# Hybrid decoder step on eight cores: u's products of the first tiles held in PSUM for the shift, w_in's u block loaded earlier, the mask of w_s later, the sample tokens inside the prompt's ff1

### Which function is being tuned?

```python
def layer(x, c, conv_prev, ...):
    mod = jax.nn.silu(c) @ w_ada + b_ada                          # (B, 6*D)
    sh1, sc1, gt1, sh2, sc2, gt2 = [m[:, None, :] for m in jnp.split(mod, N_MOD, axis=-1)]
    h = rmsnorm(x, g_mix) * (1.0 + sc1) + sh1
    p = h @ w_in                                                   # (B, T, D_IN)
    u, v, bg, cg, hin = jnp.split(p, [D_A, 2 * D_A, 2 * D_A + D_B, 2 * D_A + 2 * D_B], axis=-1)
    u = jax.nn.gelu(u)
    v = rmsnorm(jax.nn.gelu(v).reshape(bsz, t, N_HEADS_A, HEAD_DIM_A), g_v.reshape(N_HEADS_A, HEAD_DIM_A))
    a_out = u * chunk_spatial_mix(v, w_s, b_s).reshape(bsz, t, D_A)   # tril(w_s) per head, chunks of 128
    y_conv, new_conv = short_conv(cg * hin, conv_prev, w_conv)
    b_out = bg * y_conv
    mix = jnp.concatenate([a_out, b_out], axis=-1) @ w_out
    x = x + gt1 * mix
    h2 = rmsnorm(x, g_ffn) * (1.0 + sc2) + sh2
    f = jnp.square(jax.nn.relu(h2 @ w_ff1)) @ w_ff2
    x = x + gt2 * f
    return x, v.reshape(bsz, t, D_A), new_conv
# applied to 8 prompts and 128 sample tokens (D_MODEL 1024, D_A = D_B = 512, D_FF 4096); a final rmsnorm follows
```

### What does the change do?

Weight loads: w_in's u block is issued ahead of blocks 0 and 1 of w_ada. The first two tiles' u products (A_u_hold) go to four banks set aside, two groups to a bank, and stay there; the other products turn over banks 0, 1, 2 and 7 meanwhile. Once sh1 is there, A_u_out evicts them with bias and gelu. All three tiles are normalised and transposed ahead of block 1 of w_ada. Tile 1's x waits for block 3 of w_ada instead of block 1; tile 3's x waits for w_in's B block; g_v, and w_s behind it on the queue, wait for block 1. GpSimd masks w_s after the norm of the third tile instead of before it. The third tile's u goes to a buffer of its own. In phase B the sample's 18 columns are appended to the first tile's 256, so that each ff1 product of that tile is 274 wide; the separate 256 matmuls (s_ff1) are gone, a reduce per product makes its bias column, and a second relu per product takes the sample's part.

```diff
     ada_dma(3)
+    win_dma("u")
     ada_dma(0)
     ada_dma(1)
-    win_dma("u")
...
+    setup_spatial()
     ada_cols(2)
     ada_bcast(2, g1B, g1B_b, col, col_b)
...
     for j in range(2):
         n_mod(tA[0], j)
-    for j in range(2):
-        n_tr(tA[0], j)
-    ada_cols(0)
-    ada_cols(1)
-    sh_split(0, shT3, [shT_b], 0)
-    sh_split(0, shT3, [shT_b], 32)
...
-    for j in range(2):
-        n_load(tA[1], j, after=[q1_in])
-    for j in range(2):
-        n_load(tA[2], j, after=[win_b["u"]])
-    load(gvB, g_v.partition_broadcast(128), [gvB_b], "gvB")
-    load(wst3, w_s.rearrange("h t s -> t h s"), wst_b, "wst")
...
+    hold = {0: (3, 4), 1: (5, 6)}
+    ring[0] = (0, 1, 2, 7)
+    for j in range(2):
+        n_load(t1, j, after=[q3_in])
+    for j in range(2):
+        n_load(t2, j, after=[win_b["u"]])
+    load(gvB, g_v.partition_broadcast(128), [gvB_b], "gvB", after=[q1_in])
+    load(wst3, w_s.rearrange("h t s -> t h s"), wst_b, "wst")
+    for j in range(2):
+        n_tr(t0, j)
+    A_u_hold(t0, hold[0])
+    # n_stats, n_mod, n_tr of t1, for both j
+    A_u_hold(t1, hold[1])
+    ada_cols(0)
+    sh_split(0, shT3, [shT_b], 0, 0)
+    # n_stats, n_mod, n_tr of t2, for both j
+    S.op("pool", lambda e: e.affine_select(out=wst3, in_=wst3, ...), reads=wst_b, writes=wst_b)
+    ada_cols(1)
+    sh_split(0, shT3, [shT_b], 0, 1)
     win_bias("u")
-    # before: A_u(t0), norm of t1, affine_select of wst3, A_u(t1), A_v(t0), norm of t2
+    for t in (t0, t1):
+        A_u_out(t, hold[t["i"]])
+    ring[0] = range(7)
...
     for c in range(4):
+        A_u(t2, c)
...
+    for j in range(2):
+        n_load(t3, j, after=[win_b["B"]])
+        n_load(tA[4], j)
     v_bias()
     for j in range(2):
         A_v(t0, j)
     for j in range(2):
         A_vn(t0, j)
     for j in range(2):
         A_v(t1, j)
     setup_spatial_pe()
     for j in range(2):
         A_spatial(t0, j)
-    for c in range(4):
-        A_u(t2, c)
...
+    def A_u_hold(tl, hold):
+        h3, htb = h3_of(tl)
+        for c in range(4):
+            bk, bkb = banks[hold[c // 2]]
+            o = (c % 2) * TILE
+            S.op("pe", mm_group(bk[:, o:o + TILE], [(w_in_g["u"][:, k, c * 128:(c + 1) * 128], h3[:, k, 0:TILE]) for k in range(8)]),
+                 reads=[htb, win_b["u"]], writes=[bkb])
+
+    def A_u_out(tl, hold):
+        ut, ub, _ = uT_of(tl)
+        for c in range(4):
+            bk, bkb = banks[hold[c // 2]]
+            o = (c % 2) * TILE
+            act(ut[:, c * TILE:(c + 1) * TILE], bk[:, o:o + TILE], AF.Gelu_apprx_tanh, [bkb, bA_b["u"]], [ub], bias=bcol("u", c))
...
 def B_ff1(tl, f):
-        S.op("pe", mm_group(bk[:, 0:TILE], [(ff1_v[p][:, k, o:o + 128], h3[:, k, :]) for k in range(8)]),
+        w = tl["w"]                       # 274 for the first tile, else 256
+        S.op("pe", mm_group(bk[:, 0:w], [(ff1_v[p][:, k, o:o + 128], h3[:, k, 0:w]) for k in range(8)]),
              reads=[htb, ff1_b[p]], writes=[bkb])
+        if w > TILE:
+            S.op("dve", lambda e: e.tensor_reduce(out=bF[:, f:f + 1], in_=bk[:, TILE + 16:TILE + 18], axis=AX.X, op=ALU.add),
+                 reads=[bkb], writes=[bF_b[f]])
...
+        if w > TILE:
+            act(tmpA[:, f * 16:f * 16 + 16], bk[:, TILE:TILE + 16], AF.Relu, [bkb], [tmpA_b])
...
-        lambda: s_ff1(0),
-        lambda: (s_ff1(1), alias_after([f1Ts_b], [xsT_b, zhist_b]), s_relu(0)),
+        None, None,
...
-    s_jobs = {(0, 6): ncp_out, (0, 9): lambda: s_ff1(2), (0, 13): lambda: (s_ff1(3), s_relu(1)),
+    s_jobs = {(0, 6): ncp_out, (0, 31): s_relu,
```

More of the change, by code:

```diff
@@ L240, in build_nc @@
     xbc, xbc_b, _ = take("xbc", 128, F32)
-    rowst, rowst_b, _ = take("rowst", 128, F32)
+    rowst, rowst_b = xbc, xbc_b
     blk, blk_b, _ = take("blk", 2, F32)
@@ L247, in build_nc @@
     bF, _, _ = take("bF", 32, F32)
-    bF_b = bufs("bF0", "bF1")
+    bF_b = bufs(*["bF%d" % f for f in range(32)])
     hbs = [take("hb%d" % i, D, BF16) for i in range(2)]
-    hT = [take("hT%d" % i, 8 * TILE, BF16) for i in range(2)] + [hT2]
+    hT = [take("hT%d" % i, 8 * (TILE + 18 * i), BF16) for i in range(2)] + [hT2]
     g1B, g1B_b, _ = take("g1B", D, F32)
@@ L264, in build_nc @@
     x1sT, x1sT_b, _ = take("x1sT", 128, F32)
-    hsT, hsT_b, _ = take("hsT", 8 * 18, BF16)
+    hsT, hsT_b, _ = take("hsT", 8 * 16, BF16)
     hsT3 = hsT.rearrange("p (k t) -> p k t", k=8)
@@ L284, in build_nc @@
     bank_i = [0]
+    ring = [range(7)]
     def next_bank():
-        b = banks[bank_i[0] % 7]
+        b = banks[ring[0][bank_i[0] % len(ring[0])]]
         bank_i[0] += 1
@@ L418, in n_mod, with sh_split @@
         stt(hb, xt, rs, g1B, ALU.mult, ALU.mult, [xb, g1B_b] + rs_b, [hbb])
-    def sh_split(i, dst3, dst_b, c0):
+    def sh_split(i, dst3, dst_b, c0, hf=None):
         m, mb = modT[i]
-        S.op("dve", lambda e: e.tensor_copy(out=dst3[:, :, c0], in_=m[:, :, 16]), reads=[mb], writes=dst_b)
-        tt("dve", dst3[:, :, c0 + 1], m[:, :, 16], dst3[:, :, c0], ALU.subtract, [mb] + dst_b, dst_b)
+        ks = slice(0, 8) if hf is None else slice(hf * 4, hf * 4 + 4)
+        S.op("dve", lambda e: e.tensor_copy(out=dst3[:, ks, c0], in_=m[:, ks, 16]), reads=[mb], writes=dst_b)
+        tt("dve", dst3[:, ks, c0 + 1], m[:, ks, 16], dst3[:, ks, c0], ALU.subtract, [mb] + dst_b, dst_b)
     def n_tr(tl, j, k0=0, k1=8):
@@ L438, in n_tr @@
         S.op("pe", fn, reads=[hbb, identb_b], writes=[bkb])
-        act(ht.rearrange("p (k t) -> p k t", k=8)[:, k0:k1, j * 128:(j + 1) * 128],
+        act(h3_of(tl)[0][:, k0:k1, j * 128:(j + 1) * 128],
             psb[:, 0:n * 128].rearrange("p (k t) -> p k t", k=n), AF.Copy, [bkb], [htb])
@@ L444, in h3_of @@
         ht, htb, _ = hT[tl["h"]]
-        return ht.rearrange("p (k t) -> p k t", k=8), htb
+        return ht[:, 0:8 * tl["w"]].rearrange("p (k t) -> p k t", k=8), htb
     def win_job(tl, nm, c):
@@ L450, in win_job @@
         bk, bkb = next_bank()
-        S.op("pe", mm_group(bk[:, 0:TILE], [(w_in_g[nm][:, k, lo:lo + 128], h3[:, k, :]) for k in range(8)]),
+        S.op("pe", mm_group(bk[:, 0:TILE], [(w_in_g[nm][:, k, lo:lo + 128], h3[:, k, 0:TILE]) for k in range(8)]),
              reads=[htb, win_b[nm]], writes=[bkb])
@@ L479, in bcol, with uT_of @@
         return bA[:, BA_COL[nm] + c:BA_COL[nm] + c + 1]
+    def uT_of(tl):
+        if tl["i"] == 2:
+            return view(X[4][2], 4 * TILE, BF16), X[4][1], 0
+        return uT[tl["i"] % 2]
+    def A_u_hold(tl, hold):
[11 more added lines that the diff above has]
+            act(ut[:, c * TILE:(c + 1) * TILE], bk[:, o:o + TILE], AF.Gelu_apprx_tanh, [bkb, bA_b["u"]], [ub], bias=bcol("u", c))
     def A_u(tl, c):
-        ut, ub, _ = uT[tl["i"] % 2]
+        ut, ub, _ = uT_of(tl)
         bk, bkb = win_job(tl, "u", c)
@@ L611, in s_mod @@
         tt("dve", s3(swA), s3(swA), modT[isc][0][:, :, 0:16], ALU.mult, swA_b + [modT[isc][1]], swA_b)
-        tt("dve", hsT3[:, :, 0:16], s3(swA), modT[ish][0][:, :, 0:16], ALU.add, swA_b + [modT[ish][1]], [hsT_b])
+        if ish == 0:
+            dst, dst_b = hsT3, hsT_b
+        else:
+            dst, dst_b = h3_of(tB[0])
+            dst = dst[:, :, TILE:TILE + 18]
+        tt("dve", dst[:, :, 0:16], s3(swA), modT[ish][0][:, :, 0:16], ALU.add, swA_b + [modT[ish][1]], [dst_b])
         if ish == 3:
-            sh_split(3, hsT3, [hsT_b], 16)
+            sh_split(3, dst, [dst_b], 16)
     sS = {}
@@ L704, in s_wout, with s_relu @@
         tt("dve", x1sT, swA, xsT, ALU.add, swA_b + [xsT_b], [x1sT_b])
[L706 to L726, removed]
+    def s_relu():
+        tt("dve", f1Ts, tmpA[:, 0:512], tmpA[:, 0:512], ALU.mult, [tmpA_b], [f1Ts_b])
     def s_ff2(part):
@@ L785, in B_ff1 @@
         p, o = f // 4, (f % 4) * 128
-        S.op("pe", mm_group(bk[:, 0:TILE], [(ff1_v[p][:, k, o:o + 128], h3[:, k, :]) for k in range(8)]),
+        w = tl["w"]
+        S.op("pe", mm_group(bk[:, 0:w], [(ff1_v[p][:, k, o:o + 128], h3[:, k, 0:w]) for k in range(8)]),
              reads=[htb, ff1_b[p]], writes=[bkb])
+        if w > TILE:
+            S.op("dve", lambda e: e.tensor_reduce(out=bF[:, f:f + 1], in_=bk[:, TILE + 16:TILE + 18], axis=AX.X, op=ALU.add),
+                 reads=[bkb], writes=[bF_b[f]])
         rt, rb = rr[ctr["r"] % 2]
         ctr["r"] += 1
-        act(rt, bk[:, 0:TILE], AF.Relu, [bkb, bF_b[f // 16]], [rb], bias=bF[:, f:f + 1])
+        act(rt, bk[:, 0:TILE], AF.Relu, [bkb, bF_b[f]], [rb], bias=bF[:, f:f + 1])
+        if w > TILE:
+            act(tmpA[:, f * 16:f * 16 + 16], bk[:, TILE:TILE + 16], AF.Relu, [bkb], [tmpA_b])
         tt("dve", f3[:, f, :], rt, rt, ALU.mult, [rb], [f1T_b[f]])
@@ L885, in build_nc @@
     NT = SEQ // TILE
-    tA = [dict(kind="A", i=i, row0=i * TILE, x=(2 if i in (1, 3) else 0), h=(0, 1, 2, 0, 1, 0, 1, 0)[i], xr=(4, 2, 4, 2, 4, 2, 2, 2)[i],
+    tA = [dict(kind="A", i=i, w=TILE, row0=i * TILE, x=(2 if i in (1, 3) else 0), h=(0, 1, 2, 0, 1, 0, 1, 0)[i], xr=(4, 2, 4, 2, 4, 2, 2, 2)[i],
```

(74 more changed lines are left out.)

### What does the profiler show before the change?

The page is one execution under the profiler, slowest core; times in us unless marked ns, Lnnn a source line. Parts: engine busy times, 40 slices in busy tenths (PEclk is TensorE's granted clock), DMA queues, the critical chain, the costliest instruction groups (busy, mean ns, idle before and its releaser), DMA issues.

```text
span 802.8 us, 16966 instructions; the slowest of 8 cores (783.9 to 802.8 us)
## 1 busy us (share of the span) xinstructions
PE 727.3 (91%) x6232; PEld 507.2 (63%) x6232; DVE 369.4 (46%) x762; ACT 270.8 (34%) x530; POOL 143.0 (18%) x154
## 2 busy tenths in 40 slices
PE   1453999998899999969999999999999999999996
PEld 0332688765565767755596585684784774865854
DVE  1232567755567675422353353353443433533523
ACT  2142425513233333231243252351451341531521
POOL 5302301535253633301001000000000000000000
PEclk9997999999999999989999999999999999999999
DMA  9999997999888869999030020110200200200001
GB/s 148 153 205 172 205 155 118 170 197 249 175 234 147 234 99 201 187 174 149 2 107 2 26 83 2 53 55 0 106 2 27 79 1 27 80 2 27 28 1 53
DMA packets 46983, 83.05 MB, mean 103 GB/s; under 512 B 2204, under 2 KB 31654, under 8 KB 46902
## 3 DMA queue, kind: packets, MB, share of 16 engines
q0 software_dynamic: 32304, 36.70, 32.9%
q1 hardware_dynamic: 14598, 45.27, 18.4%
HBM read 101.73 MB, written 16.96 MB: 148 GB/s over the span
## 4 chain that ended last, share of the span: by engine, by line
PE 79%; DMA 13%; issue 3%; DVE 2%; POOL 2%; ACT 1%; SPq 0%; DVEq 0%; POOLq 0%; ACTq 0%
PE ps L316 70%; DMA arena<-w_in 5%; DMA arena<-x_p 4%; PE ps L875 3%; DMA arena<-w_s 3%; DVE arena L327 1%; PE ps L436 1%; ACT arena L321 1%; POOL arena L324 1%; DMA mod_scr<-arena 1%; PE ps L714 1%; PE ps L737 1%; PE ps L560 1%; PE ps L556 1%; POOL arena L99 0%
## 5 line engine op out<-in xcount | busy, mean ns | idle before, releaser
L316 PE MATMUL ps<-arena 128*128 128x256 bf16 (+1 forms) x4408 | 636.4, 306 | 13.3 <-issue 6.4
L316 PEld LDWEIGHTS ps<-arena 128*128 128x128 bf16 x4408 | 430.7, 99 | 205.5 <-issue 24.3
L324 POOL TENSOR_TENSOR arena<-arena 128x1 f32<-128x1 f32 (+3 forms) x100 | 108.3, 1085 | 600.0 <-DVE arena L397 465.2
L324 DVE TENSOR_TENSOR arena<-arena 128x256 bf16<-128x256 f32 (+5 forms) x353 | 159.0, 461 | 115.7 <-ACT arena L321 106.1
L321 ACT ACTIVATE arena<-ps,arena 128x256 f32<-128x256 f32 (+1 forms) x320 | 146.9, 471 | 147.2 <-PE ps L316 96.1
L321 ACT ACTIVATE arena<-arena 128x256 f32<-128x256 f32 (+4 forms) x101 | 76.8, 772 | 220.6 <-DVE arena L324 142.9
L324 DVE TENSOR_TENSOR arena<-ps,arena 128x512 f32<-128x512 f32 (+6 forms) x98 | 59.5, 610 | 184.1 <-PE ps L316 132.0
L327 DVE SCALAR_TENSOR_TENSOR arena<-arena 128x256 f32<-128x256 f32 (+4 forms) x118 | 96.0, 822 | 31.1 <-POOL arena L324 23.4
L321 ACT ACTIVATE arena<-ps 128x1024 bf16<-128x1024 bf16 (+5 forms) x56 | 45.7, 820 | 153.8 <-PE ps L436 93.0
L327 DVE SCALAR_TENSOR_TENSOR arena<-ps,arena 128x256 bf16<-128x256 f32 (+1 forms) x64 | 31.0, 484 | 23.7 <-PE ps L316 12.4
L436 PE MATMUL ps<-arena 128*128 128x128 bf16 x256 | 20.3, 233 | 15.6 <-DVE arena L327 15.4
(11 more groups left out here) (88 smaller groups left out, 119.1 us busy)
## 6 DMA issues: line engine op xcount, KB each, us to landing
arena<-x_p SPq DMA_DIRECT2D x32, 512.0 KB, 10.6
arena<-w_ff POOLq DMA_DIRECT2D x16, 1024.0 KB, 24.0
arena<-w_ada POOLq DMA_DIRECT2D x12, 1024.0 KB, 31.5
x_scr<-arena SPq DMA_DIRECT2D x16, 512.0 KB, 7.8
arena<-x_scr SPq DMA_DIRECT2D x16, 512.0 KB, 4.2
y_p<-arena SPq DMA_DIRECT2D x14, 512.0 KB, 2.7
arena<-w_in POOLq DMA_DIRECT2D x5, 1024.0 KB, 61.9
arena<-w_out POOLq DMA_DIRECT2D x2, 1024.0 KB, 91.6
```

The source lines that it names most:

```text
L316: ins = e.matmul(out, lhsT=l, rhs=r, start=(first and i == 0), stop=(last and i == n - 1))
L324: S.op(eng, lambda e: e.tensor_tensor(out=out, in0=in0, in1=in1, op=op), reads=reads, writes=writes)
```

### How long did it take before?

| | |
|---|---|
| median of 3 runs (lowest, highest) | 801.61 us (797.91 to 821.14) |
| the profiled execution | 804.34 us, span 802.8 us on the slowest core (783.9 to 802.8 us) |
| PE busy | 727.3 us (91%) |
| DVE, ACT, POOL busy | 369.4 (46%), 270.8 (34%), 143.0 us (18%) |
| chain that ended last | PE 79%, DMA 13%, issue 3%, DVE 2%, POOL 2% |

### Did it help?

The kernel now needs 1.4% less time.

The changed kernel takes 788.49 us, median of 4 runs, beside 800.03 us for the kernel before on the same chip: 0.9863 of it, 95% interval 0.9835 to 0.9891 (disturbed executions, longer and most of them at a lower granted clock on one die, are left out of the ratios and of the means over the cores below). The profiled execution took 784.98 us, span 783.4 us on the slowest core, 776.2 us on the fastest; before, the cores lay between 783.9 and 802.8 us.

What follows compares the result with a forecast made beforehand. Before 80 us, loads and the third tile's norm behind the mask were taken to bound the kernel; after that TensorE hardly waits. 801.6 - 14 (early) - 5 (ff1) = 783 us, range 774 to 796.

Steps and rivals of the forecast that it cites:

- ff1 term: In ff1: 256 small matmuls worth 7.2 us vanish, 18 more columns on 256 matmuls cost 2.1 us; 5 us saved.
- the return of the loads: After the early part: later loads (tile 3's x behind B, next w_ada blocks) may give back a few microseconds.
- the early term: Up to C's first product: two TensorE holes filled, C's products near 86 us against 99.78; 14 us saved.
- the 21 us: TensorE's work from v's landing near 57 us to C's first product: v, mask's transposes, mixing, biases; 80 us earliest.

### Why was the prediction right and where it failed?

The prediction was 783 us (774 to 796): 14 us less up to C's first product, 5 us less in ff1, a few microseconds perhaps returned by later loads. The kernel takes 788.49 us, 11.5 less than before. The ff1 term held, the return of the loads came, and the early term was mis-sized: 6.4 us instead of 14 on the mean of the cores, up to the biases just ahead of C's first product. Even that may flatter it: in another execution, with the same instructions up to there as the kernel before, these biases went at 95.0 us and not at 97.8, which leaves 3.6 us.

The total came this near partly by luck. Between the biases and the first ff2 the profiled execution of the change is 8.3 us shorter; the ff1 part alone made this stretch 5.9 us shorter, and 2.2 us of the 8.3 are halts of TensorE that also come and go without the change (last section). The time is 5.5 us above the forecast, and inside the range because that reached 13 us up.

**The main cause of the gain.** Two small edits make most of it, the first the larger part. The sample's ff1 columns inside the prompt's products, alone, took the kernel to 0.9917 of before, 6.6 us on the slowest core and 4.1 us on the mean of the cores. The mask behind the third tile's norm, alone, brought the biases of C and h, the mark ahead of C's first product, from 95.0 to 92.2 us (means of the cores, two profiled executions on one chip) and the mean of the cores down by 2.4 us; on the slowest core this was 0.9978 of before, with an interval up to 1.0004. On a second chip the two together gave 7.7 us on the mean of the cores, where the whole change with the spatial setup late and w_s early gave 9.1. The held u products with the new order of loads, the largest part of the diff, add 1 to 3 us: with mask and ff1 part and without them the biases go at 92.8 us, with the whole change at 91.4, which is less than this stage differs from one execution to another.

**The ff1 term was right.** 256 small matmuls of 7.2 us were to go, and 2.1 us of wider products to come. Measured, 256 products of 274 columns take 31.1 us, 121 ns each against 114: 1.8 us. Net 5 us foreseen, 4.1 us measured for the part alone: 5.9 us up to the first ff2, of which 1.8 us came back there as a wait for weights.

**The early term failed at the step "TensorE has about 21 us of work from v's landing near 57 us, so C's first product could start at 80 us, 86 with the mask".** C's first product goes at 94.3 us. Two pieces of it were mis-sized:
- The third tile's u products stand in no term of the 21 us. u's bias needs block 1 of w_ada, and these products and v's bias stand behind it. u's bias went at 57.9 us and the third tile's u products took until 64.1, 5.3 us at a granted clock of 0.50 up to 62 us, where the held ones of the second tile took 3.65 at full clock. So the first product of v went at 67.9 us, not near 60.
- From there to the biases took 24.7 us, because 5.0 us of waiting for the mask's chain was followed by matmuls at a lower clock. w_s came nearly as foreseen (71.83 us, 69 expected), but C's first product followed 22.4 us behind it, not 17. Behind w_s stand the mask, two loads that GpSimd issues, two powers, the norm of v, two gelus and two copies before the first mixing product. The two loads (1.80 us, blocks 6 and 7 of w_ada) stand there because the change moved them; what they cost was not tested.

The chain that ended last, from the issue of w_s to the first mixing product, on the slowest core of the kernel after:

```profile
51.09 20.74 DMA arena<-w_s
...
82.70 0.58 PE ps L579
```

The view by stretches of the kernel after shows the clock:

```profile
70.00:77.70 7.70, 7.70 (x37) 3.42 (x35) 3.51 (x6) 2.46 (x4) 5.74 (x5) 1.00 1.15 156
77.70:82.70 5.00, 0.02 (x2) 0.03 (x1) 3.68 (x8) 3.54 (x6) 2.27 (x3) 0.67 1.09 161
82.70:92.60 9.90, 9.57 (x53) 3.58 (x54) 4.82 (x8) 2.02 (x4) 2.21 (x2) 0.65 1.15 161
```

First numbers are the stretch, its length and TensorE's busy time; the third from the end is the granted share of the full clock. TensorE ran at full clock, stood for 5.0 us, and was then granted 0.65 on the mean of the next 9.9 us. The 17 recorded products of v in that stretch took 6.23 us; just before, at full clock, 27 such products took 6.52 us, so 17 of them 4.1: 2 us lost.

```profile
69.86 6.52 PE L317 MATMUL ps<-arena 128*128 128x512 bf16 x27
...
85.29 6.23 PE L317 MATMUL ps<-arena 128*128 128x512 bf16 x17 [0.33 <-issue]
```

The first tile's mixing lost another microsecond: the whole stretch took 10.0 us, the same work in the kernel before, at full clock, 6.8. Read microsecond by microsecond, the granted share is 0.50 from 80 to 89 us and 1.00 from 90 us on: the lower of the clock's two levels, then the upper. The Trainium skill, "TensorE: Matmul & The Clock Gate", Part 1, has these two levels in a table, 1.2 and 2.4 GHz; the trace agrees.

**Why the held products brought so little.** They did run ahead of the shift, as planned, but the path behind them had three limits within a few microseconds of each other. The change itself had put the casts of the spatial setup ahead of block 2's eviction on VectorE (24.01 us, 18.56 before), which moved the first tile's transposes from 30.7 to 33.5 us. With that undone, u's bias came 3.7 us earlier, and TensorE waited 5.5 to 8.0 us for the mask's chain: no gain there (biases at 91.5 us on the mean of the cores). With w_s loaded without its wait, the mask went 11 us earlier, and v's products were late: no gain there (91.1). With both, block 1 of w_ada came late on five of eight cores, by up to 5.4 us: 90.3. The DMA engines are full in all these slices, so what is loaded earlier can make something else later, as w_s did with block 1. The three rows of VectorE, the first from the kernel before, the others from the kernel after:

```profile
18.56 0.23 DVE L324 TENSOR_TENSOR arena<-ps,arena 128x68 f32<-128x68 f32 x1
```

```profile
20.82 0.44 DVE L965 CAST arena<-arena 2x128 bf16<-2x128 f32 x1 [1.93 <-POOL arena L923]
...
24.01 0.21 DVE L325 TENSOR_TENSOR arena<-ps,arena 128x68 f32<-128x68 f32 x1
```

The small cast on two partitions waits for GpSimd, and the eviction that TensorE needs stands behind it.

**What came back.** The prediction let later loads return a few microseconds, and named tile 3's x and w_ada. It was the weights of ff2: the first ff2 takes 32.5 us instead of 29.1. In the three edited versions of the change (spatial setup late, w_s early, both) it took 30.5, 30.4 and 29.7 us, with the ff1 part alone 30.9, with both parts and the old loads 29.4. Why it is most in this one execution was not settled.

### What carries over to other kernels?

Before work is moved ahead of a wait, list what still has to follow that wait, on every engine, and count it after the landing, not before; and when an edit frees one of several limits that lie close together, expect the next one to take the gain. A small helper that is moved forward in program order can hold the eviction that the matmul engine waits for. Where the time is that of the slowest core, judge parts by the mean of the cores too: here one part gave 6.6 us on the one and 4.1 on the other.

### What did the runs show of the hardware that was not expected?

The ff1 part alone saved 6.6 us on the slowest core and 4.1 on the mean. A possible reason for the difference shows in the traces: a halt of TensorE in the first ff1 that the profile puts down to "issue" alone, which is time in which the engine waited for nothing that the profile shows. It hit the slowest core of the kernel before for 6.41 us and another for 0.94 us, and 2 of 8 cores with the mask's move alone (4.2 and 6.1 us), each time behind the 22nd matmul after the last small ones, and none of the 48 core traces of the six kernels without the small matmuls. Core 2 of the kernel before, the timeline and then the DMA queues within the halt:

```profile
348.29 1.01 PE L316 MATMUL ps<-arena 128*128 128x256 bf16 x4 [6.41 <-issue]
```

```profile
DMA packets 293, 0.84 MB, mean 133 GB/s; under 512 B 20, under 2 KB 20, under 8 KB 292
...
q8 instruction: 1, 0.02, 2.1%
```

One packet of the instruction queue moved in it, with the DMA engines full. That the matmuls waited for their instructions behind data is what this suggests; it was not isolated. The Trainium skill, "Runtime: NRT & Kernel Launch", section "Instruction fetch mechanics", calls the cost of crossing into the next block of instructions mostly hidden; if this halt is such a fetch, this trace doesn't agree. Shorter halts of the same kind, 1 to 4 us at the sample's w_in products near 195 us, hit six of eight cores before and none in the profiled execution of the change, but came back on four or five of eight cores in its edited versions. They make up 2.2 us of the 7.1 us by which the stretch from the biases of C and h to the first ff1 is shorter in the changed kernel (the six sum to 17.8 us, by eight cores); with what the edited versions show, that share can't be counted as the change's own.
